# Causal mask by TensorE in all query tiles, and one contiguous exponential per diagonal pair

**Profiler page.** The page is one execution under the profiler, slowest core; times in us unless marked ns, Lnnn a source line. Parts: engine busy times, 40 slices in busy tenths (PEclk is TensorE's granted clock), DMA queues, the critical chain, the costliest instruction groups (busy, mean ns, idle before and its releaser), DMA issues.

```text
span 3286.4 us, 51672 instructions; the slowest of 8 cores (3279.3 to 3286.4 us)
## 1 busy us (share of the span) xinstructions
PE 3041.7 (93%) x17728; PEld 1539.9 (47%) x17728; DVE 1981.6 (60%) x2773; ACT 1669.1 (51%) x2141; POOL 1111.3 (34%) x1113
## 2 busy tenths in 40 slices
PE   3999999898989899999999999997898989999997
PEld 0444444555555554444444444444555555444443
DVE  6686783566343356559857858637463524672971
ACT  2462341438585864446346324325658588452642
POOL 4363241312222324236526624312213232340631
PEclk9999999989999999999999999998999999999998
DMA  6343453461506024456447434452350510553634
GB/s 146 58 82 57 69 95 60 78 101 18 90 7 98 2 49 83 82 99 138 74 77 158 74 69 77 85 93 50 65 92 13 85 20 14 84 88 60 126 62 96
DMA packets 72747, 244.17 MB, mean 74 GB/s; under 512 B 8080, under 2 KB 8720, under 8 KB 72496
## 3 DMA queue, kind: packets, MB, share of 16 engines
q0 software_dynamic: 53776, 206.95, 38.1%
q1 hardware_dynamic: 17568, 31.81, 3.3%
q10 hardware_dynamic: 1152, 2.10, 0.2%
HBM read 430.85 MB, written 16.78 MB: 136 GB/s over the span
## 4 chain that ended last, share of the span: by engine, by line
PE 65%; ACT 15%; DVE 9%; issue 6%; POOL 2%; DMA 1%; ACTq 0%; SPq 0%; DVEq 0%; POOLq 0%
PE PS L423 30%; PE PS L468 17%; ACT arena L875 14%; DVE arena L933 6%; PE PS L545 6%; PE PS L398 3%; PE PS L573 3%; PE PS L605 2%; PE PS L343 1%; DVE H L933 1%; PE PS L530 1%; DVE xTs L933 1%; POOL arena L1373 1%; ACT arena L767 1%; PE PS L630 0%
## 5 line engine op out<-in xcount | busy, mean ns | idle before, releaser
L423 PE MATMUL PS<-H,ring 128*128 128x512 bf16 x5632 | 1228.8, 380 | 29.1 <-DVE arena L933 21.9
L933 DVE SCALAR_TENSOR_TENSOR arena<-PS,vecs,arena 128x1023 f32<-128x1023 f32 x704 | 891.0, 1278 | 205.8 <-ACT uh L770 126.9
L423 PEld LDWEIGHTS PS<-H,ring 128*128 128x128 bf16 x5632 | 549.9, 98 | 699.3 <-issue 45.6
L767 ACT ACTIVATE arena<-PS,vecs 128x1024 f32<-128x1024 f32 x352 | 423.7, 1204 | 530.4 <-PE PS L423 529.2
L875 ACT ACTIVATE arena<-PS,kq 128x1024 bf16<-128x1024 f32 (+1 forms) x640 | 613.2, 1027 | 57.8 <-PE PS L605 31.6
L468 PE MATMUL PS<-arena 128*128 128x512 bf16 x2816 | 623.4, 380 | 7.6 <-DMA arena<-wdn 3.4
L1425 POOL TENSOR_TENSOR arena<-arena 128x1024 bf16<-128x1024 f32 x176 | 416.3, 2365 | 590.0 <-ACT arena L753 589.5
L468 PEld LDWEIGHTS PS<-arena 128*128 128x128 bf16 x2816 | 275.6, 98 | 342.4 <-issue 13.1
L605 PE MATMUL PS<-arena 128*128 128x512 bf16 (+1 forms) x1280 | 355.6, 360 | 75.2 <-ACT arena L875 73.1
L630 PE MATMUL PS<-arena 128*128 128x129 bf16 x4352 | 354.3, 221 | 30.3 <-POOL arena L1483 17.4
L630 PEld LDWEIGHTS PS<-arena 128*128 128x128 bf16 x4352 | 290.6, 98 | 151.3 <-issue 61.9
(11 more groups left out here) (111 smaller groups left out, 2352.8 us busy)
## 6 DMA issues: line engine op xcount, KB each, us to landing
ring<-wup POOLq DMA_DIRECT2D x176, 512.0 KB, 5.5
arena<-wdn POOLq DMA_DIRECT2D x64, 704.0 KB, 7.2
xTs<-xT SPq DMA_DIRECT2D x64, 256.0 KB, 8.6
ring<-wk POOLq DMA_DIRECT2D x32, 512.0 KB, 6.2
ring<-wq POOLq DMA_DIRECT2D x32, 512.0 KB, 7.7
ring<-wv POOLq DMA_DIRECT2D x32, 512.0 KB, 5.7
ring<-wo POOLq DMA_DIRECT2D x32, 512.0 KB, 5.5
outT<-xTs SPq DMA_DIRECT2D x56, 256.0 KB, 4.5
```

Of the source, the lines that this page charges most:

```text
L423: m = pe.matmul(bank(2 * p + half), lhsT=w[:, kc, 128 * part:128 * part + 128], rhs=H[half][:, kc, :], start=kc == 0, stop=kc == 7)
L767: act.activation(out=y, in_=PS[:, 1024 * p:1024 * p + 1024], func=AF.Identity, bias=vcol(C_CB + l * 44 + ch), scale=vcol(C_CW + (l * 3 + 2 ...
L933: return dve.scalar_tensor_tensor(out=out, in0=in0, scalar=scalar, in1=in1, op0=op0, op1=op1)
```

**Timings so far.**

- time, median of three: 3290.56 us
- profiled execution, its own time: 3287.94 us
- its span, slowest core (all cores): 3286.4 us (3279.3 to 3286.4)
- busy: TensorE / VectorE / ScalarE / GpSimd: 3041.7 / 1981.6 / 1669.1 / 1111.3 us
- chain that ended last, by engine: TensorE 65%, ScalarE 15%, VectorE 9%, issue 6%, GpSimd 2%
- of it the exponential, L875: 14%
- exponentials, L875 (640): 613.2 us busy, 57.8 us idle before them
- score matmuls, L605 (1280): 355.6 us busy, 75.2 us idle before them, 73.1 of it for L875
- value matmuls, L630 (4352): 354.3 us busy, 30.3 us idle before them, 17.4 of it for L1483
- GpSimd's masks, L1483 (128): 83.0 us busy, 670 ns each
- last query tile of the first sequence, 1075 to 1196 us: ScalarE busy 104.47, TensorE 109.31 of 121 us, granted clock 1.00

**Reference program.**

```python
s = einsum('bqchd,bkchd->bchqk', q, k) * 64 ** -0.5        # c: the two score maps of a head
s = where(kpos <= qpos, s, finfo.min)                      # causal
p = softmax(s, axis=-1)
attn = p[:, 0] - lam * p[:, 1]
o = einsum('bhqk,bkhe->bqhe', attn, v)                     # then a norm per head, and wo
```

**Patch.** The mask by matmul is used in all tiles. In a diagonal unit the second key tile leaves out its first 128 queries too and is written from the start of the second bank, so that its columns follow those of the first key tile: columns lo to 896 - lo of the pair hold both, and one exponential of 896 or 384 columns takes them. The value matmuls read PT at the shifted places. VectorE's product of four reciprocals with -lambda becomes a tensor_tensor with a broadcast operand. The view in `mask` on GpSimd follows the new layout, but is no longer called.

```diff
 def mask_after(t):
-    return t >= 2
+    return False
...
                         for e in range(2):
                             kt = 2 * kp + e
-                            m = pe.matmul(bank(b + e, lo), lhsT=KT[:, head, 128 * kt:128 * kt + 128], rhs=QZ[c][:, head, lo:512],
+                            if e == 0 or i < 0:
+                                out, first = bank(b + e, lo), lo
+                            else:
+                                out, first = bank(b + 1, 0, 384 - lo), lo + 128
+                            m = pe.matmul(out, lhsT=KT[:, head, 128 * kt:128 * kt + 128], rhs=QZ[c][:, head, first:512],
                                           start=True, stop=i < 0 or mask_after(t))
                         if i >= 0 and not mask_after(t):
-                            for e in range(2):
-                                m = pe.matmul(bank(b + e, lo + 128 * e, lo + 128 * e + 128), lhsT=ident, rhs=negmask, start=False, stop=True)
+                            for out in (bank(b, lo, lo + 128), bank(b + 1, 0, 128)):
+                                m = pe.matmul(out, lhsT=ident, rhs=negmask, start=False, stop=True)
...
+                            early = 128 * (kt - 4 * t) if e and i >= 0 else 0
                             for q in range(max(0, kt - 4 * t), 4):
+                                at = 512 * e + 128 * q - early
                                 m = pe.matmul(bank(bo + q // 2, 129 * (q % 2), 129 * (q % 2) + 129),
-                                              lhsT=PT[v % 3][:, 512 * e + 128 * q:512 * e + 128 * q + 128], rhs=Vb[:, kt, head, 0:129],
+                                              lhsT=PT[v % 3][:, at:at + 128], rhs=Vb[:, kt, head, 0:129],
...
-                        src = PS[:, 1024 * (U % 2):1024 * (U % 2) + 1024].rearrange("p (e q) -> p e q", e=2)[:, :, lo:512]
-                        dst = PT[v % 3].rearrange("p (e q) -> p e q", e=2)[:, :, lo:512]
-                        act.activation(out=dst, in_=src, func=AF.Exp, bias=kq2[:, 16 + p // 2:17 + p // 2], scale=SM_SCALE).then_inc(
+                        hi = 896 - lo if i >= 0 else 1024
+                        act.activation(out=PT[v % 3][:, lo:hi], in_=PS[:, 1024 * (U % 2) + lo:1024 * (U % 2) + hi], func=AF.Exp, bias=kq2[:, 16 + p // 2:17 + p // 2], scale=SM_SCALE).then_inc(
...
-                        dve.tensor_scalar_mul(out=rs2, in0=rs1, scalar1=neglam).then_inc(rvec.sem, rvec.one(T, p, 1))
+                        dve.tensor_tensor(out=rs2, in0=rs1, in1=neglam.broadcast_to([128, 4]), op=ALU.mult).then_inc(rvec.sem, rvec.one(T, p, 1))
```

More of the change, by code:

```diff
@@ L1480, in mask @@
                         v = keys.index((p, kp))
-                        both = PT[v % 3][:, lo:lo + 512 + 256].rearrange("p (a b) -> p a b", b=128)[:, 0:6:5, :]
+                        both = PT[v % 3][:, lo:lo + 1024 - 2 * lo].rearrange("p (a b) -> p a b", a=2)[:, :, 0:128]
                         pool.wait_ge(expo.sem, expo.at(T, p, kp))
```

**Effect.** Change in run time: -0.79%.

The changed kernel takes 0.9921 of the time before (95% interval 0.9903 to 0.9938): 26 us of 3290.56 less, about 3264.6 us; its two undisturbed executions took 3262.86 and 3263.12 us.

A forecast was written before the change was run, and what follows sets the result against it. ScalarE was taken to set the last query tile's pace, about 1 us per full unit. Gains of 20 (tiles 2, 3), 3.4 (tile 1) and 3 us (tile 0) made 26, discounted to 25: 3265.5 us, range 3256 to 3279.

The forecast's parts named there:

- The first diagonal exponential counts 0.107 us per pass, the second nothing: Attention's diagonal units: both exponentials shorten by 0.107 us; the 1024-column one's gain counts, the 512-column one's only lengthens ScalarE's idle time.
- Its size: Diagonal exponentials of 1113 and 687 ns in attention: 128 columns fewer shorten each by 0.107 us.
- GpSimd's mask delays the exponential behind the pair by 0.21 us, in all 64 passes: Tiles 2 and 3: value matmuls wait 0.22 us for GpSimd, delaying a later exponential; removing the masks returns 0.21 us per pass.
- The added mask matmuls fall into TensorE's slack: Tiles 2 and 3: two added matmuls per diagonal unit, 0.28 us with overlap, some 0.11 us of issue, cost nothing.
- In tile 1 only the exponential counts: Tile 1 of attention: only the first diagonal unit's shorter exponential gains, 3.4 us over 32 passes.
- The sum: Whole kernel: 20 us from tiles 2 and 3, 3.4 from tile 1, 3 from tile 0; 26 us, discounted to 25.
- Tile 0: Loop of the first diagonal unit's half loses 0.107 us exponential, 0.05 us matmul: 5 us over 32 passes, 3 kept.
- a discount of one: Whole kernel: the summed 26 us was lowered slightly to 25, for gains that meet other waits.
- The VectorE change is off the path: VectorE's changed product in attention: said to lie off the path, with no gain counted for it.

**Why the prediction was right, and where its sum was not.**

**The main cause.** In attention the pace is set by the chain from one exponential to the next. A query tile (0 to 3) has 16 passes, one for each head and score map, and each pass ends with two diagonal units, a longer and a shorter one, where the causal mask acts. The span fell by 25.2 us because this chain became shorter:

- The exponential of the first diagonal unit takes 1007 instead of 1113 ns, in all 128 passes. Made long again in the changed kernel, it alone cost 12.0 us.
- In tiles 2 and 3 the value matmuls no longer wait for GpSimd's mask. Within a tile this wait had held up the scores behind the diagonal pair, and with them an exponential, by 0.20 us in 51 of 60 pairs; at the end of a tile it had held up the last value matmuls by 0.86 us, four times. By these counts that is some 13.6 us (an estimate).
- Against that, TensorE's mask matmuls lie ahead of the first diagonal exponential and cost 0.10 us in each of the 64 passes of tiles 2 and 3, 6.4 us (an estimate).
- The scores of the first diagonal unit have 128 columns fewer. Ahead of a mask by matmul this saves 0.05 us, in all 128 passes, again 6.4 us (an estimate).

The sum of the four is 25.6 us. Moving the mask to TensorE in the old layout brought 6.4 us, the new layout with GpSimd's mask 16.1 us. Together they bring 25.2 us, 2.7 more than the two apart: the shorter scores save their 0.05 us only where a mask follows them, and with both changes this holds in 64 passes more, 3.2 us.

Point by point:

- *The first diagonal exponential counts 0.107 us per pass, the second nothing.* Right on both. By the spans the 128 columns of the first were worth 12.0 us; with the second made long again, the six cores compared took 3259.4 us where they take 3259.5 in the changed kernel. After the first ends, TensorE needs 0.14 us to start, 0.59 us for a full unit's scores and ScalarE 0.16 us more to begin, whatever the second does meanwhile. ScalarE's busy time fell by 32.5 us, and only the first unit's share of that counted.
- *Its size.* 1113 minus 1007 is 0.106 us, as estimated from the two shapes before. The Trainium skill gives 0.833 ns per column and an overlap of about 93 ns between successive activations (ScalarE: Activation LUTs, What ACT_TABLE_LOAD costs). The trace agrees: 573 ns at 384 columns and 1111 at 1024 are 0.84 ns per column, and exponentials of 1.11 us start 1.01 us apart, 0.10 of overlap.
- *GpSimd's mask delays the exponential behind the pair by 0.21 us, in all 64 passes.* The mechanism is right, 1.21 became 1.01 us, but the count is not: it was so in 51 of the 60 pairs that another pass follows. The other four pairs end their tiles; there the forecast missed the 0.86 us by which the last value matmuls waited.
- *The added mask matmuls fall into TensorE's slack.* This step failed. TensorE has idle time, but not on the way to the first diagonal exponential: with only the mask moved, that exponential came 1.11 us after its predecessor instead of 1.00. The loop of one half of the score banks (1.11 us of exponential, 0.14 to the scores, 0.59 of scores, 0.16 to the next exponential) is 2.00 us, just the two exponentials that ScalarE does meanwhile, at 1.00 us each. There was nothing in it to take up the addition: of the 0.11 us between the starts around the two mask matmuls 0.10 came through. The prediction named a slack without working out this loop.
- *In tile 1 only the exponential counts.* Too little, by the same step: the scores of the first diagonal unit with their mask were already late there (1.10 us into it), so the 128 columns fewer also count, 0.05 us. Its stages gave 2 x 2.55 = 5.1 us, where 3.4 was predicted.
- *The sum.* For tiles 2 and 3 it had 20 us, 0.32 us in each of 64 passes; a median pass lost 0.26 us (0.20 + 0.11 - 0.05), the passes without GpSimd's delay about 0.05, and the stages gave 2 x (3.79 + 3.44) = 14.5 us. Tile 0 gave 3.5 us, 3 predicted. The stages gave 23.1 us where the sum had 26; another 2.1 us came between them, which the sum did not have. That the time came within about a microsecond of the forecast is thus partly luck: 5.5 us too much in tiles 2 and 3 against 4.3 us too little in the other places, and a discount of one.
- *The VectorE change is off the path.* No run isolates it, so this is not shown. Its 64 products went from 377 to 321 ns on average (core 6), 3.6 us in all. With the new layout and that product, tile 1's passes lost 0.16 us, all of it found in the two exponential distances named above, which leaves nothing there for the product.

**What to carry to other kernels.**

Where two engines alternate over two buffers, write the loop of one buffer out with its handover times and compare it with the pace; here an engine's idle share said nothing of slack there. TensorE, idle for a tenth of the time in the last tile, let 0.10 of 0.11 us of added matmul through to the path, and ScalarE, which set the pace for most units, gave nothing back for a shorter instruction behind which it waited anyway. The columns worth taking were those of the exponential with a shorter one behind it: its end releases the next scores, and ScalarE then runs out of work before they arrive. And count the places where a wait was on the path instead of taking it for every pass: here 51 of 60, and four at the ends of the tiles that were worth four times as much each.

**What was unexpected of the hardware.**

Successive exponentials overlap in the records by 0.10 us, so that 1.11 us instructions keep a pace of 1.01 us; here the mean duration overstates their cost per unit by a tenth. And two mask matmuls of 128 columns, recorded as 0.27 us (at 1124.91 us with the mask alone), lengthened the path by only 0.10 to 0.11 us, the distance from their start to that of the matmuls behind them (1125.02 us).
